# Merge stage of a hybrid backbone step: gates, projections and w_out of four latent tiles at a time, as seven products of summed quadrants for eight

## The reference, cut to what the change touches

There are 2048 latent tokens (16 tiles of 128) and 128 context tokens (one tile); the model has 1024 columns (D). `h` is the normed and modulated input, `y_conv` and `y_sgu` have 256 columns and `y_rwkv` has 512.

## Time and profile before

| | |
|---|---|
| median of 3 runs | 3962.68 us (3943.34 to 3966.95) |
| span of the profiled execution | 3949.2 us (its own time apart from the span is not recorded) |
| TensorE products busy (PE) | 3631.6 us, 92% of the span |
| TensorE weight loads busy (PEld) | 2876.8 us, 73% |
| VectorE (DVE) busy | 1396.3 us, 35% |
| ScalarE (ACT) busy | 785.2 us, 20% |
| GpSimd (POOL) busy | 1046.3 us, 26% |
| read from HBM, written | 287.99 MB, 132.94 MB |
| mean DMA rate | 107 GB/s |

### The profile page before, as it was taken

The page is one execution under the profiler, slowest core; times in us unless marked ns, Lnnn a source line. Parts: engine busy times, 40 slices in busy tenths (PEclk is TensorE's granted clock), DMA queues, the critical chain, the costliest instruction groups (busy, mean ns, idle before and its releaser), DMA issues. The chain is left out here.

```text
span 3949.2 us, 64163 instructions
## 1 busy us (share of the span) xinstructions
PE 3631.6 (92%) x24967; PEld 2876.8 (73%) x24968; DVE 1396.3 (35%) x2878; ACT 785.2 (20%) x1467; POOL 1046.3 (26%) x1506
## 2 busy tenths in 40 slices
PE   8999999996899999999899999999999949999960
PEld 4776666763799999999889989989989934444420
DVE  2444444443654445544122222222222232222237
ACT  1222222222333333332011111111111101111113
POOL 0333333333455555554011011011011000000013
PEclk9999999997899999999899999999999969999985
DMA  8322222324333333332711111111111145765236
GB/s 292 107 101 98 94 87 98 106 96 148 89 78 88 101 100 103 102 102 68 248 41 60 41 41 60 41 41 60 41 41 59 52 157 173 257 232 183 88 111 211
DMA packets 296968, 424.33 MB, mean 107 GB/s; under 512 B 122414, under 2 KB 205996, under 8 KB 296748
## 3 DMA queue, kind: packets, MB, share of 16 engines
q1 hardware_dynamic: 259244, 349.55, 26.5%
q0 software_dynamic: 11952, 43.52, 3.4%
q10 hardware_dynamic: 25552, 27.93, 2.0%
HBM read 287.99 MB, written 132.94 MB: 107 GB/s over the span
## 5 line engine op out<-in xcount | busy, mean ns | idle before, releaser
L1813 PE MATMUL c_ps<-c_hT,front 128*128 128x128 f32 x6528 | 752.1, 276 | 18.6 <-DMA c_hT<-s_h 12.9
L1813 PEld LDWEIGHTS c_ps<-c_hT,front 128*128 128x128 f32 x6528 | 743.3, 193 | 26.5 <-DMA c_hT<-s_h 13.1
L703 PE MATMUL a_ps<-front,a_hT 128*128 128x512 f32 (+1 forms) x1088 | 416.1, 540 | 3.5 <-DVE a_mix L605 3.5
L2235 PE MATMUL e_ps<-front,e_xT 128*128 x784 | 347.7, 597 | 2.3 <-DVE e_xT L2197 2.3
L703 PEld LDWEIGHTS a_ps<-front,a_hT 128*128 128x128 f32 x1088 | 204.0, 190 | 199.5 <-issue 187.0
L697 PE MATMUL a_ps<-a_hT,front 128*128 128x128 f32 x2992 | 344.0, 277 | 2.3 <-ACT a_hT L368 2.3
L697 PEld LDWEIGHTS a_ps<-a_hT,front 128*128 128x128 f32 x2992 | 340.7, 193 | 6.2 <-issue 2.9
L2235 PEld LDWEIGHTS e_ps<-front,e_xT 128*128 128x128 f32 x784 | 149.4, 191 | 191.8 <-issue 191.8
L927 POOL TENSOR_TENSOR b_tmp<-b_tt,b_ta 128x126 f32<-128x126 f32 (+22 forms) x496 | 192.0, 387 | 241.8 <-DMA b_ta<-s_a 204.2
L1813 PE MATMUL c_ps<-c_wo,c_mT 128*128 128x512 f32 x544 | 236.3, 592 | 0.0
L1778 DVE TENSOR_TENSOR c_gs<-c_gs,c_ps 128x384 f32<-128x384 f32 x136 | 75.4, 554 | 447.0 <-PE c_ps L1813 436.1
(11 more groups left out here) (317 smaller groups left out, 5077.0 us busy)
## 6 DMA issues: line engine op xcount, KB each, us to landing
front<-in_exp_w SPq DMA_DIRECT2D x48, 1024.0 KB, 10.4
s_D<-a_shared SPq DMA_DIRECT2D x34, 768.0 KB, 5.9
front<-s_D SPq DMA_DIRECT2D x34, 768.0 KB, 7.5
s_yr<-e_yo ACTq DMA_DIRECT2D x49, 512.0 KB, 3.0
front<-s_A SPq DMA_DIRECT2D x34, 512.0 KB, 5.9
a_aw<-in_ada_w SPq DMA_DIRECT2D x32, 512.0 KB, 6.5
front<-in_w_in SPq DMA_DIRECT2D x15, 1024.0 KB, 11.7
s_A<-a_shared SPq DMA_DIRECT2D x17, 768.0 KB, 3.4
```

The source lines that it names most:

```text
L703: ins = nc.tensor.matmul(ps[:, bank, 0:width], hT[b][:, k, :], win[:, k, c:c + width], start=k == 0, stop=k == KD - 1)
L1813: return nc.tensor.matmul(out, lhsT, rhs, start=start, stop=stop)
L2235: return nc.tensor.matmul(out, lhsT, rhs, start=start, stop=stop)
```

```diff
+HALF = 2 * P
+QS = 7 * 4 * HALF
+CHUNK = 7 * 4 * P
+A11, A12, S4, A22, S1, S2, S3 = range(7)
+A21 = S3
...
+def merge_weights(gates, conv, rwkv, sgu):
+    def blocks(w):
+        return w.reshape(-1, P, D)
+    conv, rwkv, sgu = blocks(conv), blocks(rwkv), blocks(sgu)
+    proj = np.concatenate([conv[0:1], rwkv[0:2], sgu[0:1], conv[1:2], rwkv[2:4], sgu[1:2]])
+    whole = [gates[:, i * D:(i + 1) * D].reshape(KD, P, D) for i in range(3)]
+    out = np.empty((4, 4, P, 4, 4, P), np.float32)
+    for i, w in enumerate((whole[0], whole[1], proj, whole[2])):
+        w = w.reshape(2, 4, P, 2, 4, P)
+        for q, (half, side) in enumerate(((0, 0), (1, 0), (1, 1), (0, 1))):
+            out[:, i, :, q] = w[half, :, :, side].transpose(2, 1, 0, 3)
+    return out.reshape(16, P, 4, 4 * P)
...
+def load_tokens(e, scr, K, g):
+    for r in range(4):
+        src = scr["h"][4 * g + r].rearrange("p (a k n) -> a p k n", a=2, k=4)
+        for a, q in enumerate(((A11, A12), (A21, A22))[r // 2]):
+            e.dma_start(K["hS"][:, q, :, (r % 2) * P:(r % 2) * P + P], src[a]).then_inc(K["h_in"], 16)
+def load_raw(e, io, K, c):
+    at = (c % 4) * CHUNK
+    e.dma_start(K["ring"][:, at:at + 3 * 4 * P], io["w_merge"][c][:, 0:3, :].rearrange("p q n -> p (q n)"))\
+        .then_inc(K["ring_in"][c % 4], 16)
+    e.dma_start(K["ring"][:, at + 6 * 4 * P:at + CHUNK], io["w_merge"][c][:, 3, :]).then_inc(K["ring_in"][c % 4], 16)
+def load_first(e, io, scr, K):
+    load_raw(e, io, K, 0)
+    load_tokens(e, scr, K, 0)
...
+        PROD = ((0, 0), (5, 1), (6, 2), (1, 0), (4, 3), (2, 4), (3, 5))
...
+                def load_chunk(g, j, i):
+                    if g == 0:
+                        load_raw(sp, io, K, 4 * j + i)
+                    else:
+                        sp.dma_start(chunk(i), scr["ws"][4 * j + i]).then_inc(ring_in[i], 16)
...
+                def first_copy(n):
+                    act.wait_ge(s["p_ps"], 7 * n + 1)
+                    if n >= 2:
+                        act.wait_ge(s["c11_ok"], n - 1)
+                    a(s1[n % 2][:, :], ps[:, 0, 0:HALF], ACT.Copy).then_inc(s["s1_ok"], 1)
...
+                def gate(g, j, br, n):
+                    to, b = G[br % 2], n % 2
+                    act.wait_ge(s["c11_ok"], n + 1)
+                    gate_home_free(g, j, br)
+                    a(to[:, 0, :], t11[b][:, :], ACT.Sigmoid).then_inc(s["g_ok"], 1)
+                    act.wait_ge(s["c22_ok"], n + 1)
+                    a(to[:, 3, :], c22[b][:, :], ACT.Sigmoid).then_inc(s["g_ok"], 1)
+                    act.wait_ge(s["c12_ok"], n + 1)
+                    a(to[:, 1, :], u4[b][:, :], ACT.Sigmoid).then_inc(s["g_ok"], 1)
+                    act.wait_ge(s["c21_ok"], n + 1)
+                    a(to[:, 2, :], u3[b][:, :], ACT.Sigmoid).then_inc(s["g_ok"], 1)
...
+                def products(g, j, br, n):
+                    b, i = n % 2, gate_no(g, j, br)
+                    gated = G[br % 2]
+                    for k, (own, q, at, done) in enumerate(((c22[b], A22, 3, "c22_ok"), (u4[b], A12, 1, "c12_ok"),
+                                                            (u3[b], A21, 2, "c21_ok"))):
+                        pool.wait_ge(s[done], n + 1)
+                        pool.wait_ge(s["g_ok"], 4 * i + 2 + k)
+                        if br == 0:
+                            if j == 0 and g > 0:
+                                set_ended(pool, g - 1, 27)
+                            g_.tensor_tensor(mS[:, q, j, :], own[:, :], gated[:, at, :], ALU.mult).then_inc(s["pm_ok"], 1)
+                        else:
+                            g_.tensor_tensor(own[:, :], own[:, :], gated[:, at, :], ALU.mult).then_inc(s["pt_ok"], 1)
+                            pool.wait_ge(s["pt_ok"], 6 * (4 * g + j) + 3 * (br - 1) + k + 1)
+                            pool.wait_ge(s["pm_ok"], 3 * i)
+                            g_.tensor_tensor(mS[:, q, j, :], mS[:, q, j, :], own[:, :], ALU.add).then_inc(s["pm_ok"], 1)
+                def sums(g, j):
+                    n = 4 * g + j
+                    pool.wait_ge(s["pm_ok"], 9 * (n + 1))
+                    def combine(to, x, y, op):
+                        g_.tensor_tensor(mS[:, to, j, :], mS[:, x, j, :], mS[:, y, j, :], op).then_inc(s["ms_ok"], 1)
+                    combine(S1, A21, A22, ALU.add)
+                    pool.wait_ge(s["ms_ok"], 4 * n + 1)
+                    pool.wait_ge(s["ma_ok"], 2 * (n + 1))
+                    combine(S2, S1, A11, ALU.subtract)
+                    combine(S3, A11, A21, ALU.subtract)
+                    pool.wait_ge(s["ms_ok"], 4 * n + 2)
+                    combine(S4, A12, S2, ALU.subtract)
+                def mixed(g, w, n):
+                    b, mt, p = n % 2, w % 2, w // 2
+                    wi = 4 * g + w
+                    left, right = slice(p * HALF, (p + 1) * HALF), slice((2 + p) * HALF, (3 + p) * HALF)
+                    xA, xB = x_of(4 * g + 2 * mt), x_of(4 * g + 2 * mt + 1)
+                    for own, x, cols, count in ((t11[b], xA, left, None), (c22[b], xB, right, 1), (u4[b], xA, right, 2),
+                                                (u3[b], xB, left, 3)):
+                        if count is None:
+                            pool.wait_ge(s["mp_ok"], others(n))
+                            if p == 0:
+                                pool.wait_ge(x_in[2 * mt], 16 * (g + 1))
+                                pool.wait_ge(x_in[2 * mt + 1], 16 * (g + 1))
+                        else:
+                            pool.wait_ge(s["gm_ok"], 3 * wi + count)
+                        g_.tensor_tensor(x[:, cols], x[:, cols], own[:, :], ALU.add).then_inc(s["xa_ok"], 1)
...
+                def token_sums(own, g, done, k):
+                    if k == 0:
+                        combine(own, S1, A21, A22, ALU.add, done)
+                    if k == 1:
+                        dve.wait_ge(done, 4 * g + 1)
+                        combine(own, S2, S1, A11, ALU.subtract, done)
+                    if k == 2:
+                        combine(own, S3, A11, A21, ALU.subtract, done)
+                    if k == 3:
+                        dve.wait_ge(done, 4 * g + 2)
+                        combine(own, S4, A12, S2, ALU.subtract, done)
+                def weight_sums(own, c, k):
+                    def diff(to, x, y):
+                        v.tensor_tensor(own[:, to, :], own[:, x, :], own[:, y, :], ALU.subtract).then_inc(s["t_ok"], 1)
+                    if k == 0:
+                        diff(4, 6, 0)
+                    if k == 1:
+                        dve.wait_ge(s["t_ok"], 4 * c + 1)
+                        diff(5, 2, 4)
+                    if k == 2:
+                        dve.wait_ge(s["t_ok"], 4 * c + 2)
+                        diff(3, 5, 1)
+                    if k == 3:
+                        if c < 16:
+                            dve.wait_ge(s["xg_ps"], 6 * (c // 4) + (1, 2, 5, 6)[c % 4])
+                        diff(6, 2, 6)
+                def chunk_sums(c):
+                    own = chunk(c % 4).rearrange("p (q n) -> p q n", q=7)
+                    chunk_in(dve, 0, c // 4, c % 4)
+                    for k in range(4):
+                        weight_sums(own, c, k)
+                def piece_sums(p):
+                    own = piece(p).rearrange("p (q n) -> p q n", q=7)
+                    chunk_in(dve, 0, 4, 2 * p)
+                    for k in range(4):
+                        weight_sums(own, 16 + p, k)
...
+                def corner(g, at, n):
+                    b = n % 2
+                    dve.wait_ge(s["p_ps"], 7 * n + 4)
+                    v.tensor_tensor(t11[b][:, :], s1[b][:, :], ps[:, 0, 0:HALF], ALU.add).then_inc(s["c11_ok"], 1)
+                    if role(at)[0] == "g":
+                        return
+                    dve.wait_ge(s["c11_ok"], n + 1)
+                    if at >= 24:
+                        p = (at - 24) // 2
+                        v.tensor_tensor(t11[b][:, :], rowp[:, 0, p * HALF:(p + 1) * HALF], t11[b][:, :], ALU.mult)\
+                            .then_inc(s["mp_ok"], 1)
+                        return
+                    j, br = at // 6, int(role(at)[1])
+                    i = gate_no(g, j, br)
+                    dve.wait_ge(s["g_ok"], 4 * i + 1)
+                    if br == 0:
+                        if j == 0 and g > 0:
+                            set_ended(dve, g - 1, 27)
+                        v.tensor_tensor(mS[:, A11, j, :], G[0][:, 0, :], t11[b][:, :], ALU.mult).then_inc(s["mp_ok"], 1)
+                    else:
+                        v.tensor_tensor(t11[b][:, :], G[br % 2][:, 0, :], t11[b][:, :], ALU.mult).then_inc(s["mp_ok"], 1)
+                        dve.wait_ge(s["mp_ok"], others(n))
+                        if br == 2:
+                            dve.wait_ge(s["ma_ok"], 2 * (4 * g + j) + 1)
+                        v.tensor_tensor(mS[:, A11, j, :], mS[:, A11, j, :], t11[b][:, :], ALU.add).then_inc(s["ma_ok"], 1)
```

(210 more changed lines are left out.)

980 lines of the change are left out of this document (732 added, 248 removed).

## The result

The changed kernel takes 4002.04 us (median, 3975.57 to 4009.08) against 3964.81 us before (3943.34 to 3967.20): ratio 1.0097, 95% interval 1.0056 to 1.0138. It is slower by about 37 us, where 3880 us was forecast and the range ended at 3930.

What follows compares the result with a forecast made beforehand. The prediction took the merge stage to be bound by TensorE, so products saved are time saved if additions keep pace. Sum: -150 + 25 + 10 + 20 + 12 = -83, so 3880 us, range 3835 to 3930.

Steps and rivals of the forecast that it cites:

- what comes back: Merge stage: costs set against the saving of about 150 us: 25, 10, 20 and 12 us.
- short sets: Merge-stage sets with one k: TensorE takes only 3.1 us, so waits a microsecond or so, 32 times: about 25 us.
- Saving by fewer products: Merge stage: four latent tiles take 260 us against 298, by fewer products; four groups save about 150 us.
- Norms between additions: Merge stage: norms placed between the VectorE additions cost another 10 us.
- Start: Merge-stage start: five scan tiles, token and weight sums needed before first projections, DMA at its limit: about 20 us more.
- end: Merge-stage end: five tiles wait for norm and shift, where one waited 9.9 us: about 12 us more.
- The strongest rival: In-order copy, additions, gate, next copy stall all 112 sets about 2 us, ending near 4020 us; no own chance given.

## Why the prediction was wrong

**Main cause.** The changed kernel issues its loads of later scan outputs, and its stores of normed tiles, only when VectorE and ScalarE are about to need them. These engines work in program order, so they stand still for the loads and stores, and the copies and additions that free TensorE's result banks stand behind. With both kinds of DMA moved earlier (one of the loads into another, free buffer) and nothing else changed, the kernel took 3855.4 us instead of 4002.0: 147 us, where the kernel before takes 3965. Without these waits the change is a gain of about 2.6%. In the traces the merge stage, from its first product to the router's, takes 1294.7 us before, 1333.3 after the change, and 1193.3 with the DMA moved earlier. These last 140.0 us are 115.0 of idle TensorE and 25.1 of busy time, at a mean granted clock of 0.97 instead of 0.93.

**The step that failed** is the reckoning of what comes back. The prediction counted the work of the other engines (seven VectorE combinations a set, "which fits") and put 25 us for short sets and 10 us for norms between them. It put nothing for waits on loads and stores between the sets: it did not ask when each transfer is issued in the new order and which instruction stands behind its consumer. Before, the same scan-output loads took nearly as long to land (5.5 us against 6.4), and GpSimd waited for them too, but no wait of TensorE came of it between 1960 and 3160 us: gates ran up to four blocks ahead of the projections. After, TensorE depends on the next copy or combination within one set of about 12 us (56 instructions of 0.215 us). The trace has nine waits of 7 to 13 us for scan outputs (84 us) and six of 3 to 9 us for the store under the norm (36 us), and the granted clock was 0.50 in the first 2 us after each of the twelve waits of 7 us and more.

**Saving by fewer products: right.** Forecast was 260 us for four latent tiles against 298. With loads and stores moved earlier a group takes 262.2 us, and TensorE is busy for 1124.4 us in the stage instead of 1265.3 before: 141 us less, where some 150 were forecast. The pace was within it: a product instruction of 256 columns took about 0.215 us at full clock (117 in 25 us), 0.219 was assumed.

**Short sets: wrong in size, but small.** 25 us were put for VectorE's pace in the sets of one k. With the loads in time hardly any such wait is left (2.3 us at one place), and one further VectorE addition in each of the 112 sets left the time where it was, 3850.7 us. VectorE's pace bounds nothing here: the stage took 1193.6 us with these additions and 1193.3 without.

**Norms between additions: the right place, the wrong price.** The 10 us were their run time; the real price was that the norm's buffer was still being stored. SyncE issued the store behind a weight read that waits for the end of a set, 14 to 16 us after the tile was ready in the three cases with 9 us waits; in the one looked at closely it then took 8.7 us to land. Placing the stores ahead of the 1792 KB weight reads, one of them a set earlier, took 53 us off by itself (3949.5 us).

**Start: too high; end: right.** TensorE's waits from the end of the scan to the first full projections are 8.5, 1.1, 0.5, 9.4, 0.6, 1.1 and 5.7 us, 27 us. Before they were 12.9 and 5.6 us, 18.6 together (the prediction read some 25), so 8.3 came on top where 20 were forecast. At the end, from the start of the 10 us wait for a shift to the router's first product, it is 41.9 us instead of 29.5: 12.4 more, where 12 were forecast.

**Missing from the sum.** The operand sums of w_out hold TensorE up by 2.7 to 3.3 us a group (11.3 us). Nor did it count the lower clock after long waits: for the same 5533 instructions TensorE was busy 25.1 us longer with the waits (mean granted clock 0.93) than without (0.97). With the 115.0 us of idle time this accounts for all of the 140.0 us by which the stage got shorter. The medians differ by 147.

**The strongest rival** was described as a chain of copy, addition and gate that stalls every set by 2 us and ends near 4020 us. By its own terms (3963 us, less 150, plus 112 times 2, 20 and 12) that sum would be about 4069 us, so its nearness to 4002 says little. The time ended near 4020, but by another way: fifteen waits of 3 to 13 us, and most sets with none. The path is the one that the rival names (in order on VectorE and ScalarE); what held it was DMA.

**Streamed weights.** The summed weights, read anew in each later group, lift the DMA rate of the stage from about 50 to 177 GB/s. With these reads cut to 64 KB each the changed kernel took 3933.2 us, 69 us less. But with loads and stores moved earlier the same cut gave 3859.3 against 3855.4 us. So the traffic costs only through waits that the late issue makes. But there it counts: 69 of the 147 us go away with the traffic alone, and either remedy, less traffic or earlier DMA, puts the kernel below the 3965 us of before.

**Open.** How much of the start could be hidden was not tried.

## What to carry to other kernels

When a change puts side work (norms, loads of the next tile) between the small steps that free an accelerator's result banks, go through the program of each in-order engine and ask for each wait: who issues this transfer, what does the issuer itself wait for, and what stands behind. Busy shares don't tell: here no engine but TensorE was above half, and TensorE stood idle for 120 us behind late loads and stores. A few waits of 7 to 13 us under the name of an operation that lasts 0.4 us mean that this operation stood behind something else; look in the timeline at what its engine did just before.

## What was not expected of the hardware

The stores of normed tiles (512 KB), most of them issued within 2 us behind a read of 1792 KB, landed after 8.8 us (median); with these reads cut to 64 KB it was 2.8 us, and 2.9 in the kernel before. With the stores placed ahead of the full reads it was 5.3 us. The Trainium skill, DMA: Bandwidth & Descriptors, section Issuing engines are not separate DMA queues, says that DMAs of all issuing engines run on the same 16 DMA engines; the trace agrees so far as the loads of x took as long from ScalarE's queue (9.2 us median) as from SyncE's (9.4 us).

TensorE's granted clock was 0.50 in every wait of 7 us and more by its last 2 us, and stayed there when the products came back: behind the wait that ended at 2341.82 us it was 0.50 in the first 2 us, 0.66 in the next 2 and 1.00 after that.
